# A two-branch attention block on eight cores: the order in which branch A's projection units and products stand in TensorE's program

## The diff under test

The list of filler work of each branch A head is put in another order, with the same units. The four units of k stand close together, then those of g, then v, with q between them; each `pv` stands one entry later. The weight loads are issued in the order k, g, q, v. The sums of squares of one product, number 61, follow it by 1 row in place of 3.

```diff
@@ fill_order
     for h in range(8):
         pv = [("pv", 8 * (h - 1) + 6 + j) for j in range(8)]
         if h < 7:
-            row = [pv[0], ("q", h, 3), ("k", h + 1, 0), pv[1], ("g", h, 0), ("v", h + 1, 0),
-                   pv[2], ("k", h + 1, 1), ("v", h + 1, 1), pv[3], ("g", h, 1), ("q", h + 1, 0),
-                   pv[4], ("k", h + 1, 2), ("v", h + 1, 2), pv[5], ("g", h, 2), ("q", h + 1, 1),
-                   pv[6], ("k", h + 1, 3), ("v", h + 1, 3), pv[7], ("g", h, 3), ("q", h + 1, 2)]
+            row = [("q", h, 3), pv[0], ("k", h + 1, 0), ("k", h + 1, 1), pv[1], ("g", h, 0),
+                   ("k", h + 1, 2), pv[2], ("k", h + 1, 3), ("g", h, 1), pv[3], ("q", h + 1, 0),
+                   ("g", h, 2), pv[4], ("v", h + 1, 0), ("g", h, 3), pv[5], ("v", h + 1, 1),
+                   ("q", h + 1, 1), pv[6], ("v", h + 1, 2), ("v", h + 1, 3), pv[7], ("q", h + 1, 2)]
         else:
-            row = [pv[0], ("kB", 0, 0), ("q", 7, 3), pv[1], ("g", 7, 0), ("kB", 0, 1),
-                   pv[2], ("g", 7, 1), ("qB", 0, 0), pv[3], ("vB", 0, 0), ("kB", 0, 2),
-                   pv[4], ("vB", 0, 1), ("kB", 0, 3), pv[5], ("g", 7, 2), ("qB", 0, 1),
-                   pv[6], ("vB", 0, 2), ("g", 7, 3), pv[7], ("vB", 0, 3)]
+            row = [("kB", 0, 0), pv[0], ("q", 7, 3), ("g", 7, 0), pv[1], ("kB", 0, 1),
+                   ("g", 7, 1), pv[2], ("qB", 0, 0), ("vB", 0, 0), pv[3], ("kB", 0, 2),
+                   ("vB", 0, 1), pv[4], ("kB", 0, 3), ("g", 7, 2), pv[5], ("qB", 0, 1),
+                   ("vB", 0, 2), pv[6], ("g", 7, 3), ("vB", 0, 3), pv[7]]
         if h == 0:
-            row = [("q", 0, 3), ("v", 0, 3), ("k", 1, 0), ("v", 1, 0), ("g", 0, 0)] + row[6:]
+            row = [("q", 0, 3), ("v", 0, 3), ("k", 1, 0), ("k", 1, 1), ("g", 0, 0)] + row[6:]
@@ sum_lag
-    return 3 if x[0] != "pv" else 3 if x[1] < 62 else 1
+    return 3 if x[0] != "pv" else 3 if x[1] < 61 else 1
@@ weight_order
     for h in range(7):
-        out += [("k", h + 1), ("v", h + 1), ("g", h), ("q", h + 1)]
+        out += [("k", h + 1), ("g", h), ("q", h + 1), ("v", h + 1)]
```

## The computation

```python
z = rms_norm(x, norm_g) @ w_in
aq, ak, av, ag, bq, bk, bv, bg, gm = split(z)
# A: 8 heads, two softmax maps of 64-wide q and k per head, values 128 wide, ALiBi
w  = softmax(q0 @ k0.T * s - slope * |i - j|) - lam * softmax(q1 @ k1.T * s - slope * |i - j|)
oa = rms_norm(w @ v, a_subln_g) * (1 - lam_init) * silu(ag)
# B: 8 query heads, 2 key/value heads, 128 wide, per-head RMS norm and rotary positions
ob = softmax(q @ k.T * s) @ v * silu(bg)
ga, gb = sigmoid(gm)
out = rms_norm(x + (ga * (oa @ w_proj_a) + gb * (ob @ w_proj_b)) @ w_out, final_g)
```

## Where the time went without the edit

| what | us |
|---|---|
| device time, median of 3 runs | 2356.39 (2353.43 to 2364.56) |
| device time of the profiled execution | 2352.18 |
| span of its slowest core | 2350.6 |
| spans of all cores | 2316.1 to 2350.6 |
| TensorE busy | 2222.0 (95%) |
| VectorE busy | 1226.2 (52%) |
| ScalarE busy | 1220.9 (52%) |
| TensorE, projections of both branches (L591) | 820.8 |
| TensorE, products of branch A (L624, from `vr`) | 136.1 |

### One profiled run, no edit

The page is one execution under the profiler, slowest core; times in us unless marked ns, Lnnn a source line. Parts: engine busy times, 40 slices in busy tenths (PEclk is TensorE's granted clock), DMA queues, the critical chain, the costliest instruction groups (busy, mean ns, idle before and its releaser), DMA issues.

```text
span 2350.6 us, 36138 instructions; the slowest of 8 cores (2316.1 to 2350.6 us)
## 1 busy us (share of the span) xinstructions
PE 2222.0 (95%) x11721; PEld 1137.3 (48%) x11952; DVE 1226.2 (52%) x2150; ACT 1220.9 (52%) x2380; POOL 103.8 (4%) x178
## 2 busy tenths in 40 slices
PE   4898979999999999999999988999999999998998
PEld 2454545555555555555555544444444444443443
DVE  4776757777777789756676653122122122121433
ACT  5686858787787888777778864111111111111322
POOL 3000000000000000000000000000000100000000
PEclk9999989999999999999999999999999999999999
DMA  8658585775757666998799987444444644448372
GB/s 235 162 95 110 88 101 89 124 113 99 119 95 119 100 115 104 156 151 154 140 157 169 166 142 130 72 72 81 81 81 71 109 72 81 81 88 208 100 244 105
DMA packets 585046, 280.84 MB, mean 119 GB/s; under 512 B 558064, under 2 KB 558448, under 8 KB 578208
## 3 DMA queue, kind: packets, MB, share of 16 engines
q1 hardware_dynamic: 562016, 192.19, 42.1%
q0 software_dynamic: 22848, 86.32, 23.0%
HBM read 208.54 MB, written 16.78 MB: 96 GB/s over the span
## 4 chain that ended last, share of the span: by engine, by line
PE 79%; DMA 9%; DVE 6%; issue 4%; ACT 1%; DVEq 0%; SPq 0%; ACTq 0%; another core or an unknown queue 0%
PE psB L591 23%; PE psA L722 9%; PE psB L722 9%; PE psB L624 8%; PE psA L652 7%; DMA wt<-p 5%; PE psA L740 5%; PE psB L740 5%; PE psA L771 4%; PE psA L674 4%; PE psB L771 4%; DMA p<-x 2%; DMA wt<-x 1%; DVE psB L1102 1%; ACT p L824 1%
## 5 line engine op out<-in xcount | busy, mean ns | idle before, releaser
L591 PE MATMUL psB<-u,wr 128*128 128x512 bf16 x3235 | 820.8, 381 | 15.6 <-DVE qx L1108 8.6
L824 ACT ACTIVATE p<-psA 128x1024 bf16<-128x1024 f32 x512 | 525.2, 1026 | 192.2 <-PE psA L652 101.0
L591 PEld LDWEIGHTS psB<-u,wr 128*128 128x128 bf16 x3328 | 320.8, 98 | 361.8 <-issue 22.1
L824 ACT ACTIVATE p<-psA,ssq 128x1024 bf16<-128x1024 f32 x256 | 284.9, 1113 | 121.8 <-PE psA L674 105.3
L652 PE MATMUL psA<-kx,qx 96*128 96x512 bf16 (+7 forms) x1190 | 309.6, 347 | 17.7 <-ACT p L824 15.1
L722 PE MATMUL psB<-u,wr 128*128 128x512 bf16 x1004 | 225.0, 379 | 3.8 <-DVE p L1066 2.8
L722 PE MATMUL psA<-u,wr 128*128 128x512 bf16 x1005 | 225.2, 379 | 1.0
L652 PEld LDWEIGHTS psA<-kx,qx 96*128 96x128 bf16 (+1 forms) x1216 | 118.6, 98 | 133.2 <-issue 22.3
L1018 DVE TENSOR_TENSOR p<-p 128x2048 bf16<-128x2048 bf16 x128 | 156.8, 1225 | 14.0 <-DVE p L1016 0.9
L722 PEld LDWEIGHTS psB<-u,wr 128*128 128x128 bf16 x1024 | 100.1, 98 | 123.2 <-issue 2.8
L722 PEld LDWEIGHTS psA<-u,wr 128*128 128x128 bf16 x1024 | 100.2, 98 | 120.6
(11 more groups left out here) (190 smaller groups left out, 2537.2 us busy)
## 6 DMA issues: line engine op xcount, KB each, us to landing
wr<-w_in POOLq DMA_DIRECT2D x116, 512.0 KB, 5.8
wt<-x SPq DMA_DIRECT2D x16, 1024.0 KB, 7.9
wr<-w_proj POOLq DMA_DIRECT2D x32, 512.0 KB, 5.7
u<-x SPq DMA_DIRECT2D x10, 1024.0 KB, 6.6
out<-u SPq DMA_DIRECT2D x9, 1024.0 KB, 8.5
wt<-p SPq DMA_TRANSPOSE x256, 4.4
wr<-x SPq DMA_DIRECT2D x4, 1024.0 KB, 29.0
vr<-w_out POOLq DMA_DIRECT2D x2, 2048.0 KB, 28.6
```

What stands on the lines that cost most here:

```text
L591: r = eng.matmul(PS[BANK[x]][:, :], lhsT=w[:, kc, :], rhs=u_tokens(kc, x[2] * BS, BS), start=(kc == 0), stop=(kc == KC - 1))
L824: eng.activation(out=dst[:, half * 1024:(half + 1) * 1024], in_=pair(i), func=AF.Exp, scale=scale, accum_out=asum(T, m, half)).then_inc(*u ...
```

## Measured

The kernel now needs 0.57% less time.

The changed kernel takes 2349.23 us (median of 12 runs), the kernel before 2362.97 us in as many. The ratio is 0.9943, with a 95% interval of 0.9925 to 0.996: about 13 us faster. The median of the seven undisturbed executions is 2346.79 us. The forecast was 2325 us.

What follows compares the result with a forecast made beforehand. The prediction took TensorE to bound branch A, idle only at head borders: 25.7 us idle, about 5 us at low clock and some 3 us at smaller borders make 34, less 2 or 3: 2356 - 31 = 2325 us, range 2308 to 2352.

Steps and rivals of the forecast that it cites:

- TensorE is full except at the head borders, and the loads are why: Branch A: TensorE about 19.9 of 20 us busy; at head borders three 1 MB loads delay a transpose to 20.68 us.
- Each load goes alone, which is the point; the products give a little room: Branch A: k, g, v, q end some 6, 6 and 3 units apart; products one unit later give transposes about 5 us.
- A single load can still slow a transpose: 2 or 3 us back: Branch A transposes: one load alone may still delay one, so 2 or 3 us of the 34 us gain was given back.
- the sum: Branch A gain: 25.7 us idle, about 5 us at low clock, some 3 us at smaller borders, 34 us in all.
- The quickest core lies where the slow ones would land: Core spread before, 2316.1 to 2350.6 us, was taken to agree with 2325 us: slow cores would land at the quickest.
- way to a slower kernel: Branch A: four separate loads meet four transposes, later products hold buffers, stalls in four more heads: about 2400 us; slower, chance 0.07.

## Looking back

### Why the prediction was wrong: right stall, wrong size

The forecast was 31 us, to 2325 us, in a range of 2308 to 2352 us; measured were 13 us (ratio 0.9943), and 2349 us.

**The main cause of the gain** is that two 1 MB weight loads no longer run into one transpose of attention weights at the border of each branch A head. In the kernel before such a transpose took 17.8 us on core 6, with a load leaving 2.35 us ahead of it and another 2.6 us behind, where 4.3 us is the median of this stretch. TensorE waited 15.1 us in branch A of this core for the exps behind such transposes and 14.2 us more for the transposes themselves, at its products; after the change it waits for neither on any core from 130 to 900 us. Holding back the second load alone, with everything else as before, gave a ratio of 0.9922. Cutting branch A's loads to one sixteenth gave 0.9905.

**TensorE is full except at the head borders, and the loads are why.** Right. The four windows at the borders that had up to 9.5 us of idle time are full after the change, and branch A ends at 904.8 to 908.7 us on all cores (901.6 to 936.8 before). One row was read a little wrong: the transpose of 20.68 us began at 188.14 us, after two of the three loads; the one that was under way among them began at 182.4 us and took 17.8 us, so that two in a row were late. And the groups of k, g and v end 31.0, 25.0 and 12.5 us apart, which is 6, 5 and 2.5 units rather than 6, 6 and 3; each load still goes alone.

**Each load goes alone, which is the point; the products give a little room.** Half right. The new order of units and loads with the products in their old place gave 0.9895; the old order with only the products moved gave 0.9943, as much as the whole change. Either part takes TensorE's waits away. The first spaces the loads. With the second alone three loads still leave within 13 us; the first transpose among them took 4.4 us on core 6, the one at the next border 9.4 us, and TensorE waited for neither. Whether the shift against the loads or the room counts more there stays open. The two parts do not add.

**A single load can still slow a transpose: 2 or 3 us back.** The price of the change was larger, and for another reason: the later products, which the sum had at nothing. With both parts a head takes 100.83 us, with the new order alone 99.76 us. Branch A then ends some 6 us earlier, and the mean spans are 5 to 6 us shorter (2316.2 and 2335.4 us on even and odd cores, against 2321.5 and 2341.2). Half of this stands in the waits of core 6: TensorE waits 4.0 us for the squares of the products (L688) in branch A, against 1.0 us with the early products. What the rest is stays open.

**The step that failed is the sum: 25.7 us of idle time plus 8 us, read from core 6 and taken for the kernel.** For core 6 it was about right: branch A ended 31.3 us earlier, and the span fell from 2350.6 to 2327.1 us, which is 23.5 us. But its stalls were the worst of eight cores in one execution. TensorE's waits for a late transpose in branch A, straight or through an exp, were 29.3 us there and 3.0 to 19.5 us on the other seven, 11.0 us on average over all: 17.0 on the even cores and 5.0 on the odd ones. The mean spans point the same way: the even cores gained 10.7 us (2332.2 to 2321.5) and the odd ones 7.1 us (2348.3 to 2341.2). The metric is the slowest core, and that was an odd core already in 12 of the 16 undisturbed executions of the kernel before. A late core may also get part back: in one execution of each of two kernels with small loads in branch B, the 19.4 us by which core 0 ended branch A later were 11.9 us at the end.

**The quickest core lies where the slow ones would land.** Wrong. The quickest core, at 2316.1 us, is an even one. The odd cores were at 2325.7 to 2345.2 us although TensorE waited only 3.0 to 7.0 us for late transposes in their branch A (its end at 901.6 to 912.3 us). Their stalls come in branch B, where a single load slows a transpose to 15.2 us, and the change does not touch them. Cutting branch B's loads to one sixteenth took the changed kernel to 2323 us. This is a cost of its own, and no sign was found that it hides the gain: with the same cut on both, the change was worth 10.4 us, by two executions of each.

The rule that the Trainium skill gives in "DMA: Bandwidth & Descriptors", in the section on queues, rings and completion order, is that each DMA engine takes turns between its queues, packet by packet. By that rule, as an estimate from this trace, a transpose of 4.3 us beside one load of 5.8 us should land within about 10 us, and beside two within about 16 us. The 7.5 us beside one load and the 10.8 us beside two (core 0 of the kernel before) agree. The 17.8 us of core 6 beside two and the 15.2 us of core 5 in branch B beside one do not, and the reason for the excess was not settled.

The forecast's way to a slower kernel (later products hold the transposed buffers, about 2400 us) did not show: no product of branch A waits in the page after.

### What to carry to other kernels

Before a stall seen on the slowest core is priced, read the same stretch on all cores: the gain in a time set by the slowest of eight is bounded by the cores that do not have the stall, here the odd ones with stalls of their own elsewhere. Where large loads run beside transposes, look at when each leaves: a transpose with one load ahead of it and another behind took 9.8 to 19.1 us at the first head border, over the eight cores, and 7.0 to 8.9 us with the second load held back; one wait on the issuing queue did here what the reordering did. When a change has two parts that could each cure the stall, try each alone; here the reordering alone was some 8 us faster than both together in the medians of the undisturbed executions (2338.02 against 2346.79, three and seven of them, which overlap; the earlier end of branch A shows on every core).

### What the runs showed of the hardware

The time of a transpose depends on when loads leave, but not on that alone. On core 6 in branch A it took 4.4 us with loads 4.3 us ahead and 2.7 us behind, 7.5 us with one load 2.3 us ahead, and 17.8 us with loads 2.35 us ahead and 2.6 us behind. Core 0 of the kernel before had its loads at the same distances from the transpose (179.48 and 184.46 us, around 181.8), and there it took 10.8 us:

```profile
L1282 SPq DMA_TRANSPOSE wt<-p x1: 3941/3941/3941, 181.8 to 181.8; - x1
...
DMA to landing us min/median/max: 10.8/10.8/10.8
```

The same distances, to 0.1 us, gave 9.8 us on core 7 and 19.1 us on core 2. What makes the long ones, behind which the longest waits of TensorE in branch A come (8.5 us on core 6, 8.9 us on core 2), was not found.

Even and odd cores differ. In branch B a load that leaves 0.5 us behind the start of a transpose held it to 15.2 us on core 5 and 11.0 us on core 4. The odd core's answer, 1230 to 1234 us:

```profile
L1282 SPq DMA_TRANSPOSE wt<-p x1: 1369/1369/1369, 1231.1 to 1231.1; - x1
...
DMA to landing us min/median/max: 15.2/15.2/15.2
```

With small loads in branch B the difference turned round (odd 2313.2 us, even 2319.1 us on average). Why the parity of the core matters was not tried.
